# GpSimd's row gathers of an expert layer: from grouped loops with staged indices to single gathers written out

## The edit

The loop over groups is taken away and all 2048 gathers are written out. A gather takes its indices from `idx` itself, at a fixed column. The copies to `idx16`, the semaphore `staged` that told of them and the counts in `turn_taken` are gone. The waits on used slots compare with constants where they compared with register values in the loop, and the wait on the routing is done once for 32 gathers (16 at the start of the first tile), and not again for the `v` gathers. The order of the gathers and the slots are the same.

```diff
-        idx16 = sb("idx16", [P, 2, RING], U32)
...
-        staged = sem("staged")
-        turn_taken = sem("turn_taken")
...
-            def gather_group(src, t, half, column, ready, used):
-
-                pool.wait_ge(idx_ready, ready)
-                pool.sem_inc(turn_taken, 1)
-                pool.tensor_copy(idx16[:, half, :], idx[:, t, bass.ds(column, RING)]).then_inc(staged, 1)
-                for r in range(RING):
-
-                    if used is not None:
-                        pool.wait_ge(*used(r))
-                    pool.wait_ge(staged, steps[0])
-                    pool.sem_inc(turn_taken, 1)
-                    pool.indirect_dma_start(
-                        big[:, r, :], None, src,
-                        bass.IndirectOffsetOnAxis(ap=idx16[:, half, r:r + 1], axis=0),
-                        element_offset=l * NKEYS * NKEYS * D).then_inc(land[r], 16)
...
+            def u_free(l, t, n):
+
+                if n < RING:
+                    turn = l * TILES + t - 1
+                    if turn >= 0:
+                        v_free(turn, SLOTS + n)
+                else:
+                    pool.wait_ge(u_used, (l * TILES + t) * SLOTS + n - RING + 1)
+
+            def v_free(turn, n):
+
+                if n < RING:
+                    pool.wait_ge(u_used, turn * SLOTS + SLOTS - RING + n + 1)
+                    return
+                group, r = n // RING - 1, n % RING
+                if r in V_DVE:
+                    pool.wait_ge(vd_used, turn * (1 + SLOTS // RING * len(V_DVE)) + group * len(V_DVE) + V_DVE.index(r) + 2)
+                else:
+                    pool.wait_ge(vp_used, (turn * (SLOTS // RING) + group) * len(V_PE) + V_PE.index(r) + 1)
+
+            def gather(l, t, phase, n):
+
+                r = n % RING
+                src = (A["pk_u"], A["pk_v"])[phase].rearrange("l e d -> (l e) d")
+                pool.indirect_dma_start(
+                    big[:, r, :], None, src,
+                    bass.IndirectOffsetOnAxis(ap=idx[:, t, n:n + 1], axis=0),
+                    element_offset=l * NKEYS * NKEYS * D).then_inc(land[r], 16)
...
-                        gather_group(src, t, 0, 0, routed, before)
-                        with pool.Fori(0, groups // 2 - 1) as i:
-                            for k in range(2):
-                                steps[0] = i * 2 + (now + 2 + k)
-                                gather_group(src, t, 1 - k, i * (2 * RING) + RING * (1 + k),
-                                             routed if phase else i + (routings(l, t, 0) + k), through(i * 2 + k))
-                        steps[0] = now + groups
-                        gather_group(src, t, 1, SLOTS - RING, routings(l, t, PAIRS - 1), through(groups - 2))
+                    for n in range(SLOTS):
+                        if t == 0 and n == 0:
+                            pool.wait_ge(idx_ready, routings(l, 0, 0) - 1)
+                        elif n % PAIR == 0 or (t == 0 and n == TOPK):
+                            pool.wait_ge(idx_ready, routings(l, t, n // PAIR))
+                        u_free(l, t, n)
+                        gather(l, t, 0, n)
+                    for n in range(SLOTS):
+                        v_free(l * TILES + t, n)
+                        gather(l, t, 1, n)
```

More of the change, by code:

```diff
@@ L428, in differences @@
                 due(level_taken, 3)
-            steps = [0]
             table_load(0)
@@ L444, in _ @@
                     table_load(l + 1)
-                groups = SLOTS // RING
                 for t in range(TILES):
[L447 to L460, removed]
-                        gather_group(src, t, 0, 0, routed, before)
-                        with pool.Fori(0, groups // 2 - 1) as i:
-                            for k in range(2):
-                                steps[0] = i * 2 + (now + 2 + k)
-                                gather_group(src, t, 1 - k, i * (2 * RING) + RING * (1 + k),
-                                             routed if phase else i + (routings(l, t, 0) + k), through(i * 2 + k))
-                        steps[0] = now + groups
-                        gather_group(src, t, 1, SLOTS - RING, routings(l, t, PAIRS - 1), through(groups - 2))
+                    for n in range(SLOTS):
[8 more added lines that the diff above has]
+                        gather(l, t, 1, n)
         @block.tensor
```

## What the kernel has to compute

```python
def _peer_ffn(h, w_q, sub_keys, u, v):
    ...
    s_a, i_a = lax.top_k(s[:, :, 0], PK_TOPK)          # 8 heads, top 16 of 128, twice
    s_b, i_b = lax.top_k(s[:, :, 1], PK_TOPK)
    cand_s = (s_a[..., :, None] + s_b[..., None, :]).reshape(T, PK_HEADS, PK_TOPK * PK_TOPK)
    cand_i = (i_a[..., :, None] * PK_NKEYS + i_b[..., None, :]).reshape(T, PK_HEADS, PK_TOPK * PK_TOPK)
    top_s, sel = lax.top_k(cand_s, PK_TOPK)
    idx = jnp.take_along_axis(cand_i, sel, axis=-1)     # 8 x 16 rows for each token
    gate = jax.nn.softmax(top_s, axis=-1).astype(h.dtype)
    ...
        act = jax.nn.gelu(jnp.einsum('td,thkd->thk', hb, u[ib]), approximate=False)
        return jnp.einsum('thk,thkd->td', gb * act, v[ib])
```

## Baseline

| what | value |
|---|---|
| median of 3 runs | 4032.47 us (4031.11 to 4039.97) |
| profiled execution | 4040.36 us, span 4038.4 us |
| PE busy | 2474.1 us (61%) |
| DVE busy | 2353.5 us (58%) |
| POOL busy | 2150.6 us (53%) |
| ACT busy | 592.2 us (15%) |
| moved by the gathers' DMA queue | 1084.94 MB, 69.7% of the engines' span |
| all DMA | 301 GB/s over the span |
| gathers of `u` and of `v` | 1024 and 1024, median 945 ns each on POOL, 6.2 us from issue to landing |
| index copies on POOL (line 374) | 128, mean 297 ns |

### One profiled run, no edit

How to read it: one execution, slowest core, us unless ns; L and a number is a source line. 1 busy time by engine, 2 the same in 40 slices (tenths; PEclk the granted TensorE clock), 3 DMA queues, 4 the chain that set the end, 5 groups by cost and what they waited for, 6 DMA issues and landing times. The chain is left out here.

```text
span 4038.4 us, 33386 instructions
## 1 busy us (share of the span) xinstructions
PE 2474.1 (61%) x8025; PEld 1367.2 (34%) x8025; DVE 2353.5 (58%) x4802; ACT 592.2 (15%) x1169; POOL 2150.6 (53%) x2240
## 2 busy tenths in 40 slices
PE   8790096069997029308999810960699780295078
PEld 6560042024466014103464600420246560042033
DVE  2648956952534975793211389569522649857942
ACT  2210020011231012002101100200121210021021
POOL 1315677777002577777500156777771215777776
PEclk9995598589999569759999955985799895597589
DMA  5158899999316799999843688999994148999999
GB/s 171 68 209 316 345 380 375 403 392 381 137 50 253 310 393 380 383 404 377 306 154 116 229 308 348 380 370 402 393 376 146 49 178 332 358 373 378 406 390 351
DMA packets 363265, 1218.44 MB, mean 302 GB/s; under 512 B 34272, under 2 KB 34512, under 8 KB 363152
## 3 DMA queue, kind: packets, MB, share of 16 engines
q0 software_dynamic: 297968, 1084.94, 69.7%
q1 hardware_dynamic: 65184, 132.19, 9.3%
HBM read 1215.95 MB, written 1.05 MB: 301 GB/s over the span
## 5 line engine op out<-in xcount | busy, mean ns | idle before, releaser
L862 PE MATMUL PP<-big,scr 128*128 128x512 f32 x3072 | 1349.9, 601 | 1154.5 <-ACT scr L1096 1135.1
L381 POOL DMA_INDIRECT big<-in_pk_u,idx x1024 | 974.3, 951 | 608.0 <-DVE dot L1467 366.7
L1467 DVE CUSTOM_DVE_ANT_0 big<-big,MI 128x1024 f32<-128x1024 f32 x1024 | 1174.2, 1217 | 124.1 <-ACT MI L1079 98.2
L862 PEld LDWEIGHTS PP<-big,scr 128*128 128x128 f32 x3072 | 585.7, 193 | 1919.7 <-ACT scr L1096 1156.1
L381 POOL DMA_INDIRECT big<-in_pk_v,idx x1024 | 1044.4, 1020 | 346.9 <-issue 255.4
L1482 DVE SCALAR_TENSOR_TENSOR scr<-big,act_v,scr 128x1024 f32<-128x1024 f32 x256 | 329.1, 1286 | 847.5 <-DMA big<-in_pk_v,idx 835.1
L1096 ACT ACTIVATE scr<-ident,act_v 128x128 f32<-128x128 f32 x768 | 298.8, 400 | 905.4 <-PE PP L862 900.2
L509 PE MATMUL PP<-hT,wring 128*128 128x256 f32 x1344 | 296.3, 383 | 4.2 <-DMA wring<-in_pk_w_q 4.2
L441 POOL DMA_DIRECT2D scr<-in_pk_keys x4 | 4.8, 1189 | 527.3 <-DVEq L1184 287.5
L509 PEld LDWEIGHTS PP<-hT,wring 128*128 128x128 f32 x1344 | 256.7, 192 | 39.6 <-DMA wring<-in_pk_w_q 5.0
L512 PE MATMUL PP<-wring,hT 128*128 128x512 f32 x608 | 262.9, 592 | 0.0
(11 more groups left out here) (200 smaller groups left out, 1962.0 us busy)
## 6 DMA issues: line engine op xcount, KB each, us to landing
wring<-in_hg_w_in SPq DMA_DIRECT2D x16, 2048.0 KB, 7.8
wring<-in_pk_w_q SPq DMA_DIRECT2D x16, 2048.0 KB, 10.1
wring<-in_rt_w_in SPq DMA_DIRECT2D x12, 2048.0 KB, 8.0
wring<-in_at_w_in SPq DMA_DIRECT2D x9, 2048.0 KB, 7.8
big<-in_pk_u,idx POOLq DMA_INDIRECT x1024, 6.2
big<-in_pk_v,idx POOLq DMA_INDIRECT x1024, 6.2
wring<-in_hg_w_out SPq DMA_DIRECT2D x4, 2048.0 KB, 8.1
wring<-in_rt_w_out SPq DMA_DIRECT2D x4, 2048.0 KB, 7.9
```

The lines of the kernel that those rows point to most:

```text
L381: pool.indirect_dma_start(big[:, r, :], None, src, bass.IndirectOffsetOnAxis(ap=idx16[:, half, r:r + 1], axis=0), element_offset=l * NKEYS ...
L862: last = pe.matmul(ps[:, c * PANEL:(c + 1) * PANEL], DIAG[:, r, :], big[:, r, c * PANEL:(c + 1) * PANEL], start=False, stop=(end and n == ...
L1467: dve.tensor_tensor_reduce(big[:, r, :], big[:, r, :], HP, 1.0, 0.0, ALU.mult, ALU.add, dot16[:, r:r + 1]).then_inc(u_used, 1)
```

## Timing with the edit

The kernel now needs 1.3% less time.

The changed kernel takes 3977.96 us (median of 4 runs, 3969.81 to 3987.61) beside 4031.79 us for the kernel before, measured with it: a ratio of 0.9869, 95% interval 0.9837 to 0.9901, some 54 us less.

A forecast was written before the change was run, and what follows sets the result against it. Gathers were taken to bound the weighted sums, then TensorE or the DMA at about 20.5 us per 16 gathers. Four layers of 7 + 3 us give 40 us, less 4 for the DMA: 3996 us, range 3970 to 4032.

The forecast's parts named there:

- the gathers set the weighted sums' pace: Weighted sums before the change: 16 gathers take 16 x 1.25 + 1.39 = 21.4 us and limit the stage.
- TensorE as the next limit: Weighted sums after the change: TensorE or the DMA limits, at about 20.5 us for 16 gathers.
- the last weighted sum some 7 us shorter: Last weighted sum: eight groups at 20.5 us end at 4023 instead of about 4031; 7 us counted in each layer.
- The first tile's weighted sum: First tile's sum in each layer: the same limits hold, and the gain is put at 3 us.
- The price of a turn: Turn of a group on POOL: the index copy stretches two steps, 1.39 us more than two plain steps.
- The dot stage itself: Second tile's dot stage: VectorE is 97% busy, so a faster gather brings almost nothing.
- The 4 us taken off for the DMA: Deducted from the 40 us gain: the DMA, at a share of 0.93 to 1.03, may not keep its best pace.
- The way to a slower kernel: Weighted sums: fetching written-out instructions holds POOL, 6 us every second group, 192 us cost, about 4185 us; slower 0.12.

## Looking back

### Why the prediction was right

**The cause, in one piece.** The gain of 1.3% comes from the turn between two groups of 16 gathers. There the kernel before had an index copy of 0.2 us and, behind it, a gather whose wait for that copy stood in a semaphore instruction of the sequencer's own (the sequencer is the part that hands an engine its instructions). The chain of the kernel before shows such a turn in the last weighted sum. POOLq is GpSimd's sequencer, L374 the copy, L380 the semaphore instructions, L378 a register's and L381 the gather; "issue" is time for which the trace shows no wait:

```profile
3957.01 0.22 POOL idx L374
3957.23 0.02 issue
3957.25 0.02 POOLq L380
3957.27 0.56 issue
3957.83 0.03 POOLq L378
3957.86 0.04 issue
3957.91 0.04 POOLq L380
3957.95 0.10 issue
3958.05 0.48 POOL big L381
```

The first semaphore instruction is done just after the copy. The sequencer then takes 0.56 us up to its next instruction, and the gather begins 0.78 us behind the semaphore instruction. Behind another gather, 0.94 us long, that is hidden, and a step is 1.25 us in either kernel; behind a copy of 0.2 us it is not, and the engine stood idle for 0.8 us. Put back into the changed kernel, the copies alone gave a ratio of 0.9912 to the kernel before (the gap behind the copy was 0.27 us), the semaphore instructions alone 0.9930, and both together 1.000 with a gap of 0.80 us, where the change as made stands at 0.9869. It is not the presence of a semaphore instruction by itself: with the copies alone put back, the wait for the slot of the gather behind the copy stands in one too, but that one does not wait for the copy. At a turn of its last weighted sum it is over 3.0 us before the copy starts, and the gap is 0.27 us there. Neither the loop nor the waits against registers cost anything that the times show: the run with copies and semaphore instructions was written out and had constants, and took the whole of the old time, to within 0.16%.

The Trainium skill, page "Perfetto Trace Analysis", section "Per-engine timelines", describes an instruction for GpSimd's DMA as pushed to a wait queue, upon which the sequencer goes on to the next, while a sequencer-only instruction is waited for by the sequencer itself before it fetches another. The two gaps, 0.27 and 0.80 us, agree with that.

**That the gathers set the weighted sums' pace was right, and so was TensorE as the next limit.** The prediction read 21.4 us for 16 gathers and about 20.5 us for TensorE or the DMA, and had the last weighted sum some 7 us shorter. It became 6.0 us shorter (183.2 to 177.2 us from the last dot to the end). The second tiles' weighted sums became 3.1, 6.2, 3.7 and 6.0 us shorter in the four layers, 4.8 us on average, so that 7 was too much for a layer. What ends the last one now is one chain of TensorE of 167.65 us for 384 records; past the first 48, which take 23.3 us, they come at 20.6 us for 16 gathers. In the last weighted sum the products wait for no gathered row; before, they waited for one five times, 4.3 us in all, and the chain passed from TensorE to POOL and the DMA before its end.

**The first tile's weighted sum was the mis-sized term: 9.0 us a layer, where the prediction put 3.** It took the same limits, TensorE or the DMA, to hold there, and gave no sum for the 3 us. TensorE's stretch did shrink by about 3 us (170.6 to 167.5 us in the first layer). But the second tile's dots wait for VectorE, which adds the last gathered row, then routes the last 32 experts of the next tile, and only then begins. So the stage follows the last gather, not the last product. In the first layer that gather was issued 166.1 us after the last dot before and 156.6 us after it now. Half of these 9.5 us is a longer lead: the `v` gathers began 8.1 us ahead of that dot before and begin 12.8 us ahead of it now, since the `u` gathers have lost their turns too (with copies and semaphore instructions put back it is 8.2 us). The other half is the shorter time that the 128 gathers take. DVE's timeline shows the last row of the first layer's sum and the first dot behind the routing, first in the kernel before:

```profile
667.58 1.28 DVE L1482 SCALAR_TENSOR_TENSOR scr<-big,act_v,scr 128x1024 f32<-128x1024 f32 x1 [3.73 <-DMA big<-in_pk_v,idx]
...
685.03 1.22 DVE L1467 CUSTOM_DVE_ANT_0 big<-big,MI 128x1024 f32<-128x1024 f32 x1 [0.47 <-DVE idx L1453]
```

and in the changed kernel, where the last dot ahead of them started 2.3 us later (497.25 us against 494.93):

```profile
660.30 1.28 DVE L1466 SCALAR_TENSOR_TENSOR scr<-big,act_v,scr 128x1024 f32<-128x1024 f32 x1 [3.82 <-DMA big<-in_pk_v,idx]
...
677.75 1.22 DVE L1451 CUSTOM_DVE_ANT_0 big<-big,MI 128x1024 f32<-128x1024 f32 x1 [0.47 <-DVE idx L1437]
```

From the row to the first dot it is 17.45 us in both. The routing did not change; the row came earlier. TensorE still sets when that last gather may start, through the slots that it frees: in the changed kernel the chain of the last layer's first tile is 149.04 us of TensorE, then the last gathers, the landing and the routing.

```profile
3469.53 149.04 PE PP L846 x340
3618.62 0.11 issue
3618.72 1.65 POOL big L391
3620.37 0.30 issue
3620.68 0.94 POOL big L391
3621.62 0.30 issue
3621.92 0.94 POOL big L391
3622.87 0.30 issue
3623.17 7.25 DMA big<-in_pk_v,idx
```

**The price of a turn was right only in part.** The prediction charged 1.39 us to it, 0.73 us up to the first gather and 0.66 us for that gather's long run, both to the copy. The first part stands: the steps over a turn exceed a plain one by 5 to 9 us in each weighted sum before (seven turns) and by at most 0.7 us after. The long run does not belong to the copy itself: gathers of over 1.2 us are still there after the change, 59 of the 1024 of `v` against 92. In the second tiles they did go with the long turn, 53 of 512 before and 12 after, 9 with the copies alone put back and 52 with copies and semaphore instructions; in the first tiles, where VectorE also routes, they did not (39 and 47). And the cause of the 0.73 us was told only as the copy, which by itself is 0.2 us of it.

**The dot stage itself got no shorter, as forecast.** VectorE is 97% busy there and the second tile's stage lasts 156.1 us in both (first layer). What the gathers win there is their longer lead into the weighted sum. With the copies back in the dot stages alone, which takes 1.0 to 2.7 us of the 4.7 us of that lead, the following stage stayed nearly the same (727.4 against 726.1 us over four layers). What the whole of it is worth was not tested.

**The 4 us taken off for the DMA were not needed.** It keeps 409 to 410 GB/s through the last weighted sum at a share of 1.03.

**The way to a slower kernel did not come.** Fetching the written-out program is not seen to hold POOL: the two DMA queues of kind instruction have 46 and 61 packets, 46 and 67 before, a plain step stays at 1.25 us, and the idle time before a `v` gather is nowhere more than 1.1 us over its 0.30 us.

**The sum.** With 9.0 and 4.8 us a layer in place of 3 and 7, four layers give 55 us, and nothing comes off for the DMA. By the medians it is 54 us, where the forecast was 36: the time of 3978 us lies inside the range of 3970 to 4032 that was given, 18 us below the forecast of 3996. The mechanism held for the second tiles; for the first tiles, which gave two thirds of the gain, the prediction had the wrong end of the stage. A term that was 2.2 us too large and one that was 6.0 us too small partly cancel. The 60 us between the two profiled spans hold 5.4 us more than the 55, from the token mixers, which vary by as much from one execution to another.

What stays open: by the times, the copies alone (0.0043) and the semaphore instructions alone (0.0061) come to 0.0104 of the 0.0131, and with intervals of some 0.002 to 0.003 on each it can't be said from the times how much belongs to the two together. That the long gap needs both is read from the traces, where it is 0.8 us with both and 0.27 us with the copy alone. By the traces each alone costs only in the first tiles (9.6 and 13.8 us over four layers), and the second tiles' sums stay at 683.3 and 681.5 us against 682.7. With both put back those sums took 692.3 us, 9.5 us less than in the kernel before, which the times do not show. One trace each cannot say whether that is the loop and its registers or chance.

### What to carry to other kernels

Put a wait into the instruction that needs it, and do not let a semaphore instruction of the sequencer wait for a short instruction when a gather comes next: the gather begins some 0.8 us after that wait is over here, and only an engine instruction that lasts longer hides it. When two engines run at nearly the same pace, look for what each stage really ends on: here the first tile's stage ended on the last row that landed, with a fixed 17 us of routing behind it, and not on the busiest engine. Take the price of a step apart in the trace (copy 0.21 us, idle 0.83 us) before naming its cause. Before a difference of two spans is shared out, see how much the untouched stages differ.

### What the runs showed of the hardware that was not expected

A gather's own time on POOL goes with what VectorE does beside it. This was counted and not tested by an edit. Counted over both traces by what overlapped a gather most (for at least 0.3 of its time): beside dot products, whose second operand lies in PSUM, none was longer than 1.2 us (0 of 892 before, 0 of 936 after), and none where no VectorE instruction overlapped it for that long (0 of 597 and 0 of 578), while beside the weighted sum's `scalar_tensor_tensor` over rows and accumulator in SBUF 93 of 265 and 52 of 246 were, up to 2.0 us; 5 and 10 more were beside other instructions of VectorE. The Trainium skill, page "SBUF — State Buffer", section "Who interferes with whom", has a VectorE instruction with two SBUF inputs contend with a GpSimd instruction that reads SBUF, and one with at most one SBUF input outside the 2-port modes not contend. The counts for the dot products and the sums agree with it, if a gather counts as an instruction that reads SBUF, for its indices; no run here shows that. Overlap is not all of it: in the second tiles 53 of 130 `v` gathers beside such sums were long before and 12 of 120 after. In the changed kernel the gathers of `v` take 61.5 us on POOL beyond 1024 times 0.945 us, while their idle time beyond 0.30 us is 17.1 us: it is the stretched gathers, more than waits, that keep the weighted sums' gathers above the plain step.
